# Convolution with eight token phases on partitions and banded matrices, inside the first product's steps; layer norm, second product and next norm interleaved

## Time and profile before

| | |
|---|---|
| time, median of 3 (lowest to highest) | 3895.01 us (3894.45 to 3905.61) |
| profiled execution, span of the slowest core | 3892.8 us (all cores 3885.2 to 3892.8) |
| PE busy | 3313.4 us (85%) |
| DVE busy | 1944.3 us (50%) |
| ACT busy | 1665.5 us (43%) |
| chain that ended last | PE 74%, ACT 11%, issue 7%, DVE 6%, DMA 2% |
| granted TensorE clock, mean | 0.931 to 0.934 |

### The profile page before, as it was taken

The page is one execution under the profiler, slowest core; times in us unless marked ns, Lnnn a source line. Parts: engine busy times, 40 slices in busy tenths (PEclk is TensorE's granted clock), DMA queues, the critical chain, the costliest instruction groups (busy, mean ns, idle before and its releaser), DMA issues.

```text
span 3892.8 us, 47946 instructions; the slowest of 8 cores (3885.2 to 3892.8 us)
## 1 busy us (share of the span) xinstructions
PE 3313.4 (85%) x16832; PEld 1464.9 (38%) x16832; DVE 1944.3 (50%) x2821; ACT 1665.5 (43%) x2141; POOL 191.3 (5%) x248
## 2 busy tenths in 40 slices
PE   2576799998999637999999999899999566799998
PEld 0232344443434212444443333344444222334443
DVE  1587644445241156434456666544445587644445
ACT  3688531115210344111267777531115688531115
POOL 1010000000000000000001010000000000000000
PEclk8888899999999868999999999899999788899999
DMA  9241444542000201455344444144544111421222
GB/s 185 32 65 26 109 74 62 82 65 33 12 1 12 32 0 23 65 81 74 44 70 78 87 83 84 28 68 63 87 66 112 19 22 22 110 44 29 37 44 87
DMA packets 216906, 225.45 MB, mean 58 GB/s; under 512 B 36192, under 2 KB 172512, under 8 KB 216672
## 3 DMA queue, kind: packets, MB, share of 16 engines
q0 software_dynamic: 171840, 163.07, 29.6%
q1 hardware_dynamic: 44832, 59.31, 5.0%
HBM read 351.72 MB, written 33.69 MB: 99 GB/s over the span
## 4 chain that ended last, share of the span: by engine, by line
PE 74%; ACT 11%; issue 7%; DVE 6%; DMA 2%; SPq 0%; ACTq 0%; DVEq 0%; POOL 0%; POOLq 0%
PE ps L777 22%; PE ps L759 20%; PE ps L574 6%; PE ps L493 3%; PE ps L680 3%; PE ps L702 3%; PE ps L540 3%; PE ps L470 2%; PE ps L498 2%; PE ps L608 1%; PE ps L558 1%; PE ps L562 1%; ACT scr L1062 1%; PE ps L739 1%; DVE scr L1167 1%
## 5 line engine op out<-in xcount | busy, mean ns | idle before, releaser
L759 PE MATMUL ps<-h,wr 128*128 128x512 bf16 x4096 | 899.7, 379 | 34.7 <-ACT scr L1080 34.3
L777 PE MATMUL ps<-scr,wr 128*128 128x512 bf16 x4096 | 907.8, 379 | 0.0
L1080 ACT ACTIVATE scr<-ps 128x512 f32<-128x512 f32 x512 | 304.2, 595 | 1204.4 <-PE ps L759 1195.9
L1431 DVE TENSOR_TENSOR scr<-scr 128x512 bf16<-128x512 f32 x512 | 354.2, 693 | 564.0 <-ACT scr L1080 564.0
L1441 DVE SCALAR_TENSOR_TENSOR xT<-ps,mod,xT 128x512 f32<-128x512 f32 x512 | 384.2, 750 | 458.0 <-PE ps L777 458.0
L759 PEld LDWEIGHTS ps<-h,wr 128*128 128x128 bf16 x4096 | 397.3, 98 | 524.1 <-issue 55.3
L777 PEld LDWEIGHTS ps<-scr,wr 128*128 128x128 bf16 x4096 | 399.3, 98 | 479.1
L839 ACT ACTIVATE scr<-xT 128x512 bf16<-128x512 f32 x288 | 177.2, 623 | 286.1 <-DVE xT L1441 88.1
L493 PE MATMUL ps<-scr,wr 128*128 128x512 bf16 x256 | 121.9, 476 | 184.5 <-ACT xT L908 78.2
L1062 ACT ACTIVATE scr<-ps 128x1024 bf16<-128x1024 f32 (+3 forms) x256 | 218.3, 853 | 119.3 <-DVE ps L1399 66.9
L1399 DVE TENSOR_TENSOR ps<-ps,scr 128x128 f32<-128x128 f32 (+1 forms) x448 | 197.6, 494 | 131.3 <-PE ps L680 130.3
(11 more groups left out here) (127 smaller groups left out, 2981.5 us busy)
## 6 DMA issues: line engine op xcount, KB each, us to landing
wr<-w_ff POOLq DMA_DIRECT2D x64, 1024.0 KB, 10.6
wr<-w_mod POOLq DMA_DIRECT2D x40, 1024.0 KB, 12.0
xT<-xin SPq DMA_DIRECT2D x56, 256.0 KB, 10.3
scr<-w_mod POOLq DMA_DIRECT2D x8, 1024.0 KB, 16.0
scr<-fbias POOLq DMA_DIRECT2D x16, 512.0 KB, 6.9
k_out<-wr SPq DMA_DIRECT2D x32, 256.0 KB, 2.4
v_out<-wr SPq DMA_DIRECT2D x32, 256.0 KB, 2.8
xd<-xT SPq DMA_DIRECT2D x32, 256.0 KB, 4.0
```

What stands on the lines that cost most here:

```text
L759: mm = pe.matmul(ps[:, (v - 1) % 3, :], w1[:, k, (c % 4) * 128:(c % 4 + 1) * 128], h[:, k, tb * TB:(tb + 1) * TB], start=(k == 0), stop=(k ...
L777: mm = pe.matmul(ps[:, 3 + (v - 1) % 3, :], w2[:, k % 4, oc * 128:(oc + 1) * 128], hid[:, k, tb * TB:(tb + 1) * TB], start=(k == 0), stop= ...
L1080: act.activation(out=rl[(v - 1) % 2], in_=ps[:, (v - 1) % 3, :], func=AF.Relu).then_inc(s_relu, 1)
L1431: dve.tensor_tensor(out=hid[:, c, tb * TB:(tb + 1) * TB], in0=r, in1=r, op=ALU.mult).then_inc(s_hid, 1)
```

```diff
+NPH = 8
+NW = 36
+NSH = 5
+CLAG = 6
...
+        zn = [scr[:, 13312 + 1152 * i:14464 + 1152 * i].bitcast(BF16).rearrange("p (a s w) -> p a s w", a=NPH, s=NSEG)
+              for i in range(2)]
+        sg = [scr[:, 15616 + 512 * i:16128 + 512 * i] for i in range(2)]
+        zph = [scr[:, 10240 + 288 * i:10528 + 288 * i].bitcast(BF16).rearrange("p (g s w) -> p g s w", g=2, s=NSEG)
+               for i in range(5)]
+        zev = [scr[:, 11680 + 512 * i:12192 + 512 * i].rearrange("p (g n) -> p g n", g=2) for i in range(2)]
+        zsq = [scr_bf16(12704 + 256 * i, 512).rearrange("p (g n) -> p g n", g=2) for i in range(2)]
+        zcs = [scr_bf16(16640 + 256 * i, 512).rearrange("p (g n) -> p g n", g=2) for i in range(2)]
+        band = [scr_bf16(17152 + 640 * i, 1280).rearrange("p (a n) -> p a n", a=2 * NSH) for i in range(2)]
+        phw = scr_bf16(18432, 8)
+        taps = [scr_f32(18496 + 80 * i, 80).rearrange("p (a n) -> p a n", a=2 * NSH) for i in range(3)]
...
+            if c < 5:
+                return scr[:, c * 2048:(c + 1) * 2048]
+            if c < 7:
+                return wr[c - 3][:, :].bitcast(F32)
+            return scr[:, 13312:15360]
...
+        def applied(r, q):
+            if r != 3:
+                return [q - BEHIND] if BEHIND <= q < 32 + BEHIND else []
+            if q >= 32:
+                return [q - 16] if q < 48 else []
+            return [2 * q - 48, 2 * q - 47] if q >= 24 else []
...
+            def pw1(i):
+                c, tb = i // 4, i % 4
+                g, cc = c // 2, c % 2
+                w1 = wtile(('pw1', 0, g))[:, 0:4096].rearrange("p (k n) -> p k n", k=8)
+                w.wait_ge(*tile_ready(TILE_AT['pw1', 0, g]))
+                w.wait_ge(s_h, (8 + tb + 1) * 8)
+                if i >= 2:
+                    w.wait_ge(s_zp, i - 1)
+                    w.wait_ge(s_sg, i - 1)
+                for half in range(2):
+                    at = 256 * half + cc * 128
+                    for k in range(NCH):
+                        mm = pe.matmul(ps[:, 2 * (i % 2) + half, :], w1[:, k, at:at + 128],
+                                       h[:, k, tb * TB:(tb + 1) * TB], start=(k == 0), stop=(k == NCH - 1))
+                    mm.then_inc(s_pw1, 1)
+            def taps_product(Q):
+                w.wait_ge(s_fwd[Q % 5], 32 * (Q // 5 + 1))
+                w.wait_ge(s_band, Q + 1)
+                if Q >= 2:
+                    w.wait_ge(s_zev, 2 * (Q - 1))
+                for gi in range(2):
+                    for d in range(NSH):
+                        mm = pe.matmul(ps[:, 4 + Q % 2, gi * 256:(gi + 1) * 256], band[Q % 2][:, gi * NSH + d, :],
+                                       zph[Q % 5][:, gi, :, d:d + 32], start=(d == 0), stop=(d == NSH - 1))
+                mm.then_inc(s_dw, 1)
+            def z_stat(Q):
+                if Q == 0:
+                    w.wait_ge(s_rstd, 12)
+                for bank, src, s in ((6, zcs, s_zcast), (7, zsq, s_zsq)):
+                    w.wait_ge(s, Q + 1)
+                    for gi in range(2):
+                        mm = pe.matmul(ps[0:8, bank, 0:256], phw, src[Q % 2][:, gi, :], start=(Q == 0 and gi == 0),
+                                       stop=(Q == 31 and gi == 1))
+                mm.then_inc(s_zst, 1)
+            def spread(n):
+                tb, half = n // 2, n % 2
+                w.wait_ge(s_fin, 4 if half else 3)
+                w.wait_ge(s_fln, 2)
+                if n >= 3:
+                    w.wait_ge(s_ct, 16 * ((n - 3) // 2) + 15 + (n - 3) % 2)
+                src = cmr if half else crs
+                for a in range(NPH):
+                    mm = pe.matmul(ps[:, n % 3, a * 64:(a + 1) * 64],
+                                   S('phase', a)[0:8, :].to_broadcast([8, 128]), src[:, tb * 64:(tb + 1) * 64],
+                                   start=True, stop=True)
+                mm.then_inc(s_bcm, 1)
             def conf(l):
...
+                w.wait_ge(s_relu, n_f1(l - 1, NG - 1, NTB - 1, G - 1))
+                w.wait_ge(s_fres, n_f2(l - 1, NG - 1, NTB - 1, NCH - 1))
+                for i in range(32 + CLAG + 1):
+                    if 0 <= i - CLAG < 32:
+                        taps_product(i - CLAG)
+                    if 0 <= i - CLAG - 1 < 32:
+                        z_stat(i - CLAG - 1)
+                    if i < 32:
+                        pw1(i)
+                    if i == 0:
+                        for q in range(32 - LAG, 32):
+                            stat(2 * l, q)
+                for n in range(3):
+                    spread(n)
+                for tb in range(NTB):
+                    if tb < 3:
+                        spread(3 + 2 * tb)
+                    for oc in range(NCH):
+                        q = tb * NCH + oc
+                        w2 = wtile(('pw2', 0, oc // 4))[:, 0:4096].rearrange("p (k n) -> p k n", k=8)
+                        w.wait_ge(*tile_ready(TILE_AT['pw2', 0, oc // 4]))
+                        w.wait_ge(s_zs, (tb + 1) * 8)
+                        if q >= 2:
+                            w.wait_ge(s_cres, q - 1)
                         for k in range(NCH):
...
+                            mm = pe.matmul(ps[:, 3 + q % 2, :], w2[:, k, (oc % 4) * 128:(oc % 4 + 1) * 128],
                                            h[:, k, tb * TB:(tb + 1) * TB], start=(k == 0), stop=(k == NCH - 1))
...
+                        mm.then_inc(s_pw2, 1)
+                        if q >= LAG:
+                            stat(2 * l + 1, q - LAG)
+                        if oc == 0 and tb < 2:
+                            spread(4 + 2 * tb)
...
-                barrier(pe, w, l, 'norm1')
                 conf(l)
-                barrier(pe, w, l, 'mix')
-                for q in range(32 - LAG):
-                    stat(2 * l + 1, q)
                 mlp(l)
...
+            def z_evict(Q):
+                w.wait_ge(s_dw, Q + 1)
+                if Q >= 2:
+                    w.wait_ge(s_ret[Q % 2], 32 * (Q // 2))
+                    w.wait_ge(s_zcast, Q - 1)
+                    w.wait_ge(s_zst, Q - 1)
+                for gi in range(2):
+                    act.activation(out=zev[Q % 2][:, gi, :], in_=ps[:, 4 + Q % 2, gi * 256:(gi + 1) * 256],
+                                   func=AF.Identity, bias=S('cf_dbp', 2 * Q + gi)).then_inc(s_zev, 1)
+                w.wait_ge(s_zev, 2 * Q + 2)
+                act.activation(out=zsq[Q % 2], in_=zev[Q % 2], func=AF.Square).then_inc(s_zsq, 1)
+            def swish(n):
+                tb, c = n // 8, n % 8
+                olg, olb = SM_OFF['cf_lg'][0], SM_OFF['cf_lb'][0]
+                w.wait_ge(s_ct, 2 * n + 2)
+                act.activation(out=h[:, c, tb * TB:(tb + 1) * TB], in_=ctt[n % 3], func=AF.Silu,
+                               bias=sm[:, olb + c:olb + c + 1], scale=sm[:, olg + c:olg + c + 1]).then_inc(s_zs, 1)
             def conf(l):
...
+                for q in range(32, 40):
+                    norm(2 * l, q)
                 table('sigmoid_and_others')
+                gate_half(0)
+                for q in range(40, 32 + BEHIND):
+                    norm(2 * l, q)
+                for i in range(1, 32 + CLAG):
+                    if i >= CLAG:
+                        z_evict(i - CLAG)
+                    if i < 32:
+                        gate_half(i)
+                table('natural_log_exp_and_others')
+                w.wait_ge(s_fin, 3)
+                act.activation(out=crs, in_=crs, func=AF.Ln, bias=S('eps', 0)[0:8, :]).then_inc(s_fln, 1)
+                w.wait_ge(s_fln, 1)
+                act.activation(out=crs, in_=crs, func=AF.Exp, scale=-0.5).then_inc(s_fln, 1)
+                table('silu_and_others')
                 for c in range(NCH):
...
+                    swish(c)
+                for q in range(32):
+                    if q < 24:
+                        swish(8 + q)
+                    else:
+                        table('natural_log_exp_and_others')
+                    norm(2 * l + 1, q)
...
-                            if g == 0 and 32 + q < 32 + BEHIND:
+                            if g == 0 and q < 16:
...
+            def gated(i):
+                c, tb = i // 4, i % 4
+                ob1 = SM_OFF['cf_b1'][0]
+                w.wait_ge(s_sg, i + 1)
+                if tb == 0 and c >= 2:
+                    for Q in range(4 * (c - 2), 4 * (c - 1)):
+                        w.wait_ge(s_fwd[Q % 5], 32 * (Q // 5 + 1))
+                val = ps[:, 2 * (i % 2), :].rearrange("p (s n a) -> p s a n", s=2, a=NPH)
+                gate = sg[i % 2].rearrange("p (s n a) -> p s a n", s=2, a=NPH)
+                for j in range(2):
+                    op = dve.scalar_tensor_tensor(out=zn[c % 2][:, :, 2 * tb + j, 2:34], in0=val[:, j],
+                                                  scalar=sm[:, ob1 + c:ob1 + c + 1], in1=gate[:, j], op0=ALU.add,
+                                                  op1=ALU.mult)
+                op.then_inc(s_zp, 1)
```

(177 more changed lines are left out.)

320 lines of the change are left out of this document (81 added, 239 removed).

## The result

The changed kernel takes 3644.99 us (median of 5; 3895.08 us before): ratio 0.9345, 95% interval 0.9308 to 0.9381. The forecast was 3605 us, range 3575 to 3655 us. The profiled execution spans 3641.6 us on its slowest core, 251 us less than before.

A forecast was written before the change was run, and what follows sets the result against it. TensorE was taken to bound only the dense parts of a 614 us stretch, barrier-separated stages the rest. New terms 180 + 25 + 70 + 40 = 315 us save 299 us: 3596 us, put at 3605 us for delayed DMAs, range 3575 to 3655 us.

The forecast's parts named there:

- The first product and the convolution are all that TensorE sets: Layer 1's 614 us stretch before: TensorE sets only two dense parts, 110 and 217 us; the rest is barrier-separated stages.
- Steps of the first product with the taps inside: Merged first product and convolution: 3.46 us of product matmuls plus 1.08 and 0.43 us, so 4.97 us in 26 steps.
- The convolution's matmuls drop from 217 us to about 35 us: Convolution in layer 1: eight phases share one pass, leaving about 35 us of added matmuls instead of 217 us.
- The tail behind the last step of the first product: After the first product's last step: seven steps of about 1.5 us, plus about 10 us latency ending in DMA round trips.
- The 9 us allowed for DMAs that may be delayed: Whole kernel: 3596 us raised to 3605 us because 160 new small DMAs, two or three steps ahead, may delay a few.
- Six steps ahead of the first taps product: Start of the new stretch: six steps of 3.46 us, plus some 8 us waiting for the fourth token block's norm.
- Finish of the statistics, spread and eight normalised chunks: Between tail and second product: statistics finish, spread and eight chunks at two 0.69 us VectorE operations each, 25 us.
- The second product is VectorE's: Second product: VectorE sets 2.2 us a group, 24 groups, then eight at the same pace, 70 us.
- MLP groups with a norm inside at 2.79 us: Start of layer 1's MLP: groups with a norm follow at 2.79 us, so the 13th comes 40 us on.
- The way to be slower: Merged steps: DMA round trips with two return buffers set about 13 us for each of 38 steps, 3920 us; slower 0.01.

## Why the prediction was right, and about 40 us short

**Main cause of the outcome.** With eight phases on the partitions, 31 taps become five banded matrices, 320 matmuls of 256 columns for 992 of 512. In the kernel before, this stage took 218 us and TensorE was busy all through it (216.5 of 217 us). With five of the 31 taps in the old kernel, the 26 other matrices and their matmuls left out and all else unchanged, 160 matmuls of 512 columns, as many columns as the 320 of 256, took 36.5 us and the kernel 181 us less. That is most of the 250 us gained. The remaining 70 us are what running the stages together adds. One part of it was measured: with layer norm's normalising put ahead of the second product again, the part from the last statistics to the MLP took 28 us more in the mean of the cores (on one core 130.6 us for 107.2 us). The rest, evictions, casts, squares and statistics moved from a stage of their own into the first product's steps, is read from the two traces only: before, 137 us lay between the last tap and the second product, in which TensorE was busy for 35 us; after, the tail of 34 us and the finish of 24 us remain.

**The first product and the convolution are all that TensorE sets; the rest are stages behind barriers, in which one engine works at a time.** Right in the main. In the 136 us between convolution and second product the three engines were busy for 35, 64 and 73 us, so they overlapped a little.

**Steps of the first product with the taps inside, 4.97 us each.** The mechanism was right, the term mis-sized: 26 steps took 140 us and not 129 us. The regular ones take 5.2 us and every fourth 5.5 us: ten matmuls of 256 columns come to 1.21 us and not to half the price of ten of 512 (1.08 us), four statistics ones to 0.53 us and not 0.43 us. Another 3 us went into a stall beside a weight load; it was gone when that load ran later.

**The convolution's matmuls drop from 217 us to about 35 us.** Right in kind: they kept TensorE busy for 44.6 us, the excess being the dearer 1.21 us for ten and the low clock of the tail.

**The tail behind the last step of the first product: seven times 1.5 us and 10 us of latency, 20.5 us.** This step failed: 33.5 us. The tail was priced by TensorE's work, but with no first product in it most steps were a chain of taps product, eviction, cast and band, 5.65 us, the product itself slowed to 2.3 us at a granted clock of 0.70. Building the band before the cast cut the tail from 33 to 25 us and the kernel by 8 us (the median over the dies; 11 us by the lowest times). One DMA wait of 4 to 5 us was the other part. When two 1 MB weight loads ran some steps later, forward DMAs landed in 2.6 us instead of 6.6 us, that wait was gone, and the stretch of steps, tail and finish took 5 us less; of the kernel's time 2 us (median over the dies) to 6 us (lowest times) came of it. The 9 us allowed for DMAs that may be delayed were thus of the right kind, but the DMAs were the smaller part.

**Six steps ahead of the first taps product, and a wait of some 8 us for the norm of the fourth token block.** Mis-sized: 37 us from the end of layer 0's MLP to the first taps product against 29 us predicted. The wait came earlier than at the fourth block: the third step of the first product stood 6.2 us for the gate of the first step, which ScalarE had behind four operations of the norm and a table load of 1.3 us; VectorE itself waited 3.3 us for ScalarE there.

**Finish of the statistics, spread and eight normalised chunks, 25 us.** It took 24 us.

**The second product is VectorE's, 70 us.** It took 82 us on the slowest core, and TensorE held most of it: TensorE was busy for 77 of 83 us, VectorE for 59 us. VectorE's three operations come every 2.05 us, near the 2.2 us predicted, and TensorE's groups every 1.94 us. Left out were TensorE's own spreads inside this stage, 16 small fp32 matmuls each, four of them for 9.7 us, and the low clock at its start: a granted clock of 0.50 in the finish and 0.75 in the 22 us after it. That clock costs about 5 us: the five cores where it was 0.91 or more in these first 22 us took 77.3 to 77.9 us, the three at 0.73 to 0.75 took 82.0 to 82.4 us. Three waits in the last token block add 5.5 us, one for SiLU and two for the residual; there VectorE also applies the next norm, which the prediction priced at nothing when it put the last eight groups at the same pace.

**MLP groups with a norm inside at 2.79 us, 40 us to the 13th group.** The pace was right, the label wrong: the row at 1569.8 us is the 15th group, and 40 us at 2.79 us are 14 groups, which lead to the 15th. It comes 39.3 us on in the changed kernel.

In sum, 37 + 140 + 34 + 24 + 82 = 317 us where 275 us were predicted, 42 us more. The predicted sum gave 3596 us, and the measured 3645 us are 49 us above it: these 42 us, 4 us for the norms in the MLP's 16th to 19th groups, and 3 us elsewhere. The forecast of 3605 us had 9 us added for late DMAs, so it missed by 40 us. The errors don't cancel: the finish and the MLP groups were put about 1 us too long, every other term too short. The time still lies in the stated range, 10 us below its upper end.

**The way to be slower**, DMA round trips that set the steps through only two return buffers, at 13 us for each step, was refuted by the trace: steps kept 5.2 to 5.5 us with the return DMAs landing in 3.7 us at the median and 7.9 us at the longest. No run shows the 13 us. The mechanism did appear once: in the step beside the weight load ScalarE waited 4.6 us for a return DMA.

## What to carry to other kernels

A stage that hides well inside another's steps has to be priced once more for the steps in which the host stage is over: follow one item through all engines and ask whether an engine's program order makes it wait for something that it doesn't need. Here two swapped calls gave 8 to 11 us. Small DMAs with a deadline should be kept apart in time from bulk loads, even from another engine's; and count the serial little matmuls (spreads, statistics) that an interleaved stage puts on the busiest engine, at the clock that the pause before them leaves. A pause on TensorE can cost twice: here the idle tail was followed by a second product that took about 5 us longer on the cores where the clock came back late.

## What the runs showed of the hardware

- A 72 KB copy inside SBUF, issued by SyncE, landed in 2.6 us at the median with no bulk load beside it and in 6.6 us while GpSimd's load of 1 MB was under way (11.8 us for that load then, 10.3 us when it ran later). The Trainium skill, page "DMA: Bandwidth & Descriptors", section "Issuing engines are not separate DMA queues", says that DMAs run on the same 16 engines and interleave whoever starts them; the trace agrees.
- After the tail, in which TensorE was idle for half of the time, the granted clock was 0.50, the level of 1.2 GHz: a spread of 16 fp32 matmuls of 64 columns took 3.6 us there and 1.96 us later at the full clock. The Trainium skill, page "TensorE: Matmul & The Clock Gate", section "What's actually happening", has the throttled state as the default that activity releases; the trace agrees.
- Issuing one of these small DMAs kept SyncE's queue for about 0.6 us. Four steps, 21 us, have 20 of them, about 12 us, so this was no limit in the steps; but four in a row delay the next by 2.5 us.
